# Attention scores of two heads as products over half of TensorE's rows, three products in place of four

## The chip, the cores and the metric

The kernel runs on one core of a Trainium2 chip. The metric is the device time of one execution in microseconds (us). A profiled execution gives the rows below; a core has TensorE (PE; its weight loads are PEld), VectorE (DVE), ScalarE (ACT), GpSimd (POOL) and SyncE (SP), and DMA queues that SyncE and ScalarE fill (SPq, ACTq).

## The reference

Two transformer-like layers follow each other over 2048 tokens of width 1024, all in float32. The part that the change touches is the attention of the first layer:

```python
p = jnp.einsum('bsd,de->bse', rmsnorm(x, norm1_g), w_in)     # u | dq dk dv | sq sk sv
# differential attention: 4 heads, each with two sets r of queries and keys of width 64
s = einsum('bqhrd,bkhrd->bhrqk', q, k) * 64 ** -0.5          # causal, blocks of 128 queries
p = softmax(where(mask, s, -inf))
out = (p[:, :, 0] - lam * p[:, :, 1]) @ v                    # v has width 128
# stick-breaking attention: 4 heads of width 64
z = einsum('bqhd,bkhd->bhqk', q, k) * 64 ** -0.5
a = where(mask, exp(log_sigmoid(z) + suffix_sums(log_sigmoid(-z))), 0)
out = a @ v
```

Around it stand a pooling branch, an output projection, a gated feed-forward layer, and a second layer (gated spatial mixing and retention) with its own projections. None of them changes.

## The kernel before

**Split numbers.** TensorE's fast 32-bit form (fp32r) keeps fewer bits than float32. So most operands are stored as two parts, high and low, with x = xh + xl. A projection is `product` (lines 1441 to 1444): three matmuls, high by high, high by low, low by high; low by low is left out. Transposes and the products with softmax weights use full float32.

**Order of the work.** The tokens are treated in four chunks of 512 (c = 0 to 3). `order_of_work` makes one list of steps; each engine's program walks through the list and issues its own part of each step, in that order, with semaphore waits between engines. Two generators make the list. `projections()` yields after each piece of projection or feed-forward work (0.7 to 2.9 us); `attention()` yields after each half step. A string of digits, `HALF_STEPS`, one digit for each of 1452 places, says how many half steps of attention are put behind each yield of the projections; the digits add up to 749. Steps that come later than the one that makes them are kept by `in_halves(n, fn)`, which runs them n half steps later.

**Scores.** In the attention a block x is one block of 128 queries by up to 512 keys, for a pair: the two sets r = 0, 1 of a differential head (j = 0 to 3), or two stick-breaking heads (j = 4, 5). There are 240 such pairs. `scores(c, x, r)` of the generator takes one of two PSUM banks (`sring`), issues the score step for one r, and, after r = 1, releases keys and queries and asks for the next loads (`load_ahead`). In the softmax heads each r has its half step: scores, `soft_max` on VectorE (mask where it is the last block, and a negated maximum), `soft_exp` on ScalarE. The bank is free again after `soft_exp` ("ex"). In the stick-breaking heads each r has two half steps: scores and three activations on ScalarE (`sb_logs`), and the scan on VectorE (`sb_scan`) one half step later, which frees the bank ("sz"); then the weights, the transposes (`turn`) 5 and the product with values (`weigh`) 7 half steps later.

On TensorE (`scores`, lines 1532 to 1542) one step is two matmuls over all 128 rows of the array. The keys lie in SBUF as high in partitions 0 to 63 and low in 64 to 127; the queries are stored twice, in both halves:

```python
pe.matmul(o, qq[:, 0, r, :], kk[:, r, 0:w], start=True, stop=False)
pe.matmul(o, qq[:, 1, r, :], kk[:, r, 0:w], start=False, stop=True)
```

The first is (high query) x (high + low key), the second (low query) x (high + low key): four partial products in two matmuls, of w = 128 to 512 columns.

**Stores and loads.** Queries and keys come from projections with 128 partitions, 64 for each r. `store_qk` makes high and low parts; `put_qk` (line 1756) writes them to the scratch tensors QS and KS with DMAs from ScalarE's queue, one for each part a and each r: four for a unit. `load_q` (line 2572) reads a tile of queries into QQ with two DMAs from SyncE, one for each half of the partitions; `load_k` (line 2557) reads a block of keys with one.

Of the kernel before, what the change touches and what calls it, by code (L numbers as in the profile page):

```python
# [20 lines left out]
CT = 512  # L21
# [188 lines left out]
def attention_cost(c):  # L210
# [4 lines left out]
HALF_STEPS = (  # L215
    "0000000000000000000000000000000000000000000000000000000000000000000000000000010000111121120202000201"
    "0100422022200001030001614242110110200310031121040380020010000010020100011000001202021000010000000002"
    "3121101100010000000020002013000020200101000001011001010000200020000002100010401102227000000000031000"
    "0001200201101100100012212000102201002000000000001010001300200101001010021112111011100011000002000011"
    "1000000100000000301042400001003010203110100000000100000000000010000000401010000020000011000001100020"  # L220
    "4020100000000010001201010010010000000000100100020000100000101101000010000000100002002002000002000200"
    "0000000100001100101001010110200200110202001101101002122003020100118000102120120000001002000001010010"
    "0000100100100100120120031110020002000000010200100200000100011120112111011100003000030110100010001012"
    "0000200220111100112210101000000010000000110020000120100260111010021010000110000001010001000000000010"
    "0000010001020000001000000200000000000010120200020000031001101001100010200001001010030103002011000010"
    "0001000010000200000000020001000000000000010000010101013102003100300020011000210001000020010012100010"
    "0001123000100220000001010002001000011000031001000000100010000222222111130050000010001120000100000100"
    "0200200201212200001000100200001110110010000200020010110000200000000001020000000100010100001100101210"
    "1020310101000000000010010001000001001000000000200010011110010120120000200001101022231011100020010110"
    "0000100020000200210010011002010110000100102110101317"  # L230
)
# [6 lines left out]
def order_of_work():  # L238
# [773 lines left out]
    def attention():  # L1012
# [63 lines left out]

        def scores(c, x, r):
            b, before = sring.take(("ex", x["x"], r) if x["j"] < 4 else ("sz", x["x"], r))
            do(("scores", c, x["x"], r, x["j"], x["qt"], x["kb"], x["w"], kslot[c, x["j"], x["kb"]],
                qslot[c, x["j"], x["qt"]], b, before))  # L1080
            if r:
                if x["qt"] == 3:
                    released["k"].append(("sc", x["x"], r))
                if x["last"]:
                    released["q"].append(("sc", x["x"], r))
                load_ahead()
            return b

# [44 lines left out]
        for c in range(NC):  # L1133
# [6 lines left out]
            def soft_exp(x, r):  # L1140
                m = x["g"] % 4
                s, before = pch.take(("tp", x["x"], 0) if r == 0 else ("cmb", x["x"]))
                x["p"].append(s)
                do(("soft_exp", x["x"], r, m, x["kb"], x["w"], x["b"][r], s, before, m_after[m]))
# [14 lines left out]
            for j in range(4):  # L1159
                for qt in range(4):  # L1160
                    tile = []
                    for kb in range(nc):
                        x = dict(j=j, qt=qt, g=4 * j + qt, kb=kb, w=CT if kb < c else 128 * qt + 128, first=kb == 0,
                                 last=kb == c, x=xid, p=[], b=[])
                        xid += 1
                        m = x["g"] % 4
                        for r in range(2):
                            x["b"].append(scores(c, x, r))
                            do(("soft_max", x["x"], r, m, x["kb"], x["w"], x["b"][r], x["last"], m_after[m]))
                            soft_exp(x, r)  # L1170
                            if r == 0:
                                tile.append(x)
                                if x["last"]:
                                    in_halves(2 * lag - 1 - early - 2 * c, lambda xs=tile: weigh_all(xs))
                                in_halves(2 * lag - early, lambda x=x: combine(x), True)
                                in_halves(2 * lag, lambda x=x: turn(x, 0, x["p"][0], ("cmb", x["x"])))
                                in_halves(2 * lag + 2, lambda x=x: weigh(c, x, 0, 128), True)
                            yield from half(softmax_cost(c, x["w"]) / 2)
# [6 lines left out]
            def sb_logs(x):  # L1185
                x["a"], before = aslot.take(("tp", x["x"], x["r"]))
                do(("sb_logs", x["x"], x["r"], x["w"], x["b"], x["a"], before))

            def sb_scan(x, carry):
                x["c"], cbefore = cslot.take(("sz", x["x"], x["r"]))  # L1190
                do(("sb_scan", x["x"], x["r"], x["w"], x["b"], x["a"], x["c"], cbefore, x["first"],
                    None if x["first"] else (carry["x"], carry["c"])))

            behind = {}
            for j in (4, 5):
                for qt in range(4):
                    for kb in range(nc)[::-1]:
                        for r in range(2):
                            x = dict(j=j, qt=qt, kb=kb, w=CT if kb < c else 128 * qt + 128, first=kb == c, last=kb == 0, x=xid, r=r)
                            x["b"] = scores(c, x, r)  # L1200
                            sb_logs(x)
                            in_halves(1, lambda x=x, carry=behind.get(r): sb_scan(x, carry))
                            in_halves(3, lambda x=x: do(("sb_weights", x["x"], x["r"], x["w"], x["a"])))
                            in_halves(5, lambda x=x: turn(x, x["r"], x["a"], ("ew", x["x"], x["r"])))
                            in_halves(7, lambda x=x: weigh(c, x, x["r"], 64), True)
                            behind[r] = x
                            for _ in range(2):
                                yield from half(sticks_cost(c, x["w"]) / 2)
                        xid += 1
# [39 lines left out]
def build(nc, I, const, out, scr):  # L1249
    with ExitStack() as ctx:  # L1250
# [17 lines left out]
        KVF = sbt("KVF", 8192)  # L1268
        QQ = sbt("QQ", 1536, FR)
        PP = sbt("PP", 5120)  # L1270
# [115 lines left out]
        def queries(s):  # L1386
            return QQ[:, 512 * s:512 * s + 512]

# [49 lines left out]
        def tensor_program(pe):  # L1438
# [93 lines left out]

            def scores(c, x, r, j, qt, kb, w, ks, q, b, before):
# [131 lines left out]
        def scalar_program(act):  # L1665
# [804 lines left out]
        def sync_program(sp):  # L2470
# [86 lines left out]
            def load_k(c, j, kb, s, after):  # L2557
                for e in after:
                    on.wait_ge(*e)
                sp.dma_start(keys_of(s).bitcast(F32), KS[j, kb, :, :, :].rearrange("p r t -> p (r t)")).then_inc(  # L2560
                    *landed(f"s_k{s}", ("k", c, j, kb)))
# [163 lines left out]
```

## Time and profile before

| | us |
|---|---|
| median of 3 runs | 3771.59 |
| lowest and highest run | 3767.28, 3772.35 |
| the profiled execution | 3769.78 |
| its span, first to last instruction | 3768.1 |
| TensorE busy | 3626.7 |
| VectorE, ScalarE, GpSimd busy | 1876.9, 1685.5, 794.9 |

The span is what the rows count from; 1.7 us lie around it. Matmuls overlap in the records: each one's duration reaches past the start of the next, so what a matmul costs is read from the distance of two starts. "Idle before" is the time in which the engine had nothing to do just before an instruction, with what ended it. TensorE's granted clock was 0.987 of its full 2.4 GHz on average.

### The profile page before, as it was taken

What the parts mean: (1) busy time and instruction counts of PE and PEld (TensorE: products, weight loads), DVE (VectorE), ACT (ScalarE), POOL (GpSimd) and SP (SyncE); (2) the same over time, 40 slices, a digit from 0 to 9 for tenths busy, and PEclk for the clock granted to TensorE, in tenths of its full rate; (3) what the DMA queues carried; (4) which work ended last, traced back from release to release, by engine and by line L of the source; (5) the groups of instructions that cost most, each with busy time, mean ns of one, the idle gap of its engine ahead of it and who ended that gap; (6) DMA issues with size and microseconds to landing.
All of it is one profiled execution on the core that took longest, in us unless ns stands there. A gap on an engine that the chain in (4) does not pass through costs nothing.

```text
span 3768.1 us, 51945 instructions
## 1 busy us (share of the span) xinstructions
PE 3626.7 (96%) x19752; PEld 3110.5 (83%) x19752; DVE 1876.9 (50%) x4056; ACT 1685.5 (45%) x3457; POOL 794.9 (21%) x704
## 2 busy tenths in 40 slices
PE   8998889999999999999999999999999999999998
PEld 7887878888777898888888988888878988888787
DVE  4345564545646745546645645334468752111443
ACT  4334644556655454445644444434456542111322
POOL 3443333444444331100011101111000000000100
PEclk9999999999999999999999999999999999999999
DMA  6877657677676667555454555445453465545454
GB/s 184 262 235 221 199 169 262 223 269 250 248 278 212 215 220 285 173 187 191 157 185 149 190 206 210 171 176 182 159 207 135 149 230 184 198 179 202 175 191 149
DMA packets 328202, 759.82 MB, mean 202 GB/s; under 512 B 53137, under 2 KB 212881, under 8 KB 271634
## 3 DMA queue, kind: packets, MB, share of 16 engines
q1 hardware_dynamic: 266898, 720.83, 54.8%
q10 hardware_dynamic: 61056, 35.67, 3.7%
q8 instruction: 158, 2.59, 0.3%
q14 instruction: 90, 0.74, 0.1%
HBM read 581.00 MB, written 175.39 MB: 201 GB/s over the span
## 4 chain that ended last, share of the span: by engine, by line
PE 81%; DVE 8%; ACT 4%; issue 2%; ACTq 2%; DMA 2%; POOL 0%; SPq 0%; DVEq 0%
PE PS L1442 22%; PE PS L1444 22%; PE PS L1443 22%; PE PS L1560 3%; PE PS L1550 3%; PE PS L1541 2%; PE PS L1542 2%; PE PS L1574 1%; PE PS L1520 1%; ACTq L1781 1%; DVE BIG L2030 1%; DVE PP L2176 1%; ACT BIG L1735 1%; DMA GB<-scratch_YS 1%; DVE PT L2133 0%
## 5 line engine op out<-in xcount | busy, mean ns | idle before, releaser
L1442 PE MATMUL PS<-BIG,WF 128*128 128x512 f32 (+1 forms) x1792 | 685.7, 383 | 7.0 <-DVE BIG L2030 5.3
L1444 PE MATMUL PS<-BIG,WF 128*128 128x512 f32 (+1 forms) x1792 | 674.7, 377 | 0.0
L1443 PE MATMUL PS<-BIG,WF 128*128 128x512 f32 (+1 forms) x1792 | 674.4, 376 | 0.0
L1442 PE MATMUL PS<-WF,BIG 128*128 128x256 f32 (+1 forms) x1888 | 648.7, 344 | 10.8 <-POOL WF L2429 5.8
L2429 POOL TENSOR_TENSOR WF<-RAW,WF 128x512 fp32r<-128x512 f32 x380 | 501.4, 1343 | 634.4 <-ACT WF L1680 634.3
L1444 PE MATMUL PS<-WF,BIG 128*128 128x256 f32 (+1 forms) x1888 | 633.5, 336 | 0.0
L1443 PE MATMUL PS<-WF,BIG 128*128 128x256 f32 (+1 forms) x1888 | 632.8, 335 | 0.0
L1442 PEld LDWEIGHTS PS<-WF,BIG 128*128 128x128 f32 x1888 | 362.1, 192 | 50.2 <-ACT BIG L1724 5.2
L1442 PEld LDWEIGHTS PS<-BIG,WF 128*128 128x128 f32 x1792 | 341.5, 191 | 68.2 <-ACT BIG L1735 3.3
L1444 PEld LDWEIGHTS PS<-BIG,WF 128*128 128x128 f32 x1792 | 340.9, 190 | 62.4
L1444 PEld LDWEIGHTS PS<-WF,BIG 128*128 128x128 f32 x1888 | 361.7, 192 | 36.9
L1443 PEld LDWEIGHTS PS<-WF,BIG 128*128 128x128 f32 x1888 | 362.4, 192 | 35.7 <-issue 2.2
L1443 PEld LDWEIGHTS PS<-BIG,WF 128*128 128x128 f32 x1792 | 341.5, 191 | 59.0 <-issue 0.3
L1789 ACT ACTIVATE PP<-PS,SM 128x512 f32<-128x512 f32 (+3 forms) x320 | 199.1, 623 | 350.7 <-DVE SM L2101 343.7
L2456 POOL TENSOR_TENSOR AT<-XS,AT 128x512 fp32r<-128x512 f32 x88 | 114.4, 1300 | 1113.6 <-ACT AT L1852 1113.6
L2101 DVE TENSOR_REDUCE SM<-PS 128x1 f32<-128x512 f32 (+3 forms) x320 | 193.4, 607 | 157.2 <-PE PS L1542 152.3
L1680 ACT ACTIVATE WF<-RAW 128x1024 fp32r<-128x1024 f32 x190 | 199.3, 1053 | 128.4 <-issue 104.8
L2190 DVE TENSOR_TENSOR XH<-PS,XH 128x512 f32<-128x512 f32 x224 | 151.2, 686 | 209.4 <-PE PS L1444 209.1
L1442 PE MATMUL PS<-WF,AT 128*128 128x512 f32 x584 | 236.1, 404 | 0.6 <-DVE XH L2190 0.5
L1443 PE MATMUL PS<-WF,AT 128*128 128x512 f32 x584 | 230.8, 395 | 0.0
L1444 PE MATMUL PS<-WF,AT 128*128 128x512 f32 x584 | 230.7, 395 | 0.0
L1852 ACT ACTIVATE AT<-XS 128x512 fp32r<-128x512 f32 x88 | 55.6, 632 | 380.3 <-DVE XS L2195 380.3
(230 smaller groups left out, 6277.4 us busy)
## 6 DMA issues: line engine op xcount, KB each, us to landing
WF<-scratch_WS SPq DMA_DIRECT2D x264, 1024.0 KB, 5.0
scratch_WS<-WF SPq DMA_DIRECT2D x110, 1024.0 KB, 6.7
W<-scratch_WS SPq DMA_DIRECT2D x66, 1024.0 KB, 5.0
RAW<-in_w_in SPq DMA_DIRECT2D x84, 512.0 KB, 4.4
KV<-scratch_KS SPq DMA_DIRECT2D x60, 512.0 KB, 5.8
QQ<-scratch_QS SPq DMA_DIRECT2D x192, 128.0 KB, 5.1
XH<-in_x SPq DMA_DIRECT2D x32, 512.0 KB, 6.4
scratch_QS<-STG ACTq DMA_DIRECT2D x96, 128.0 KB, 3.9
```

The source lines that it names most:

```text
L1442: pe.matmul(o, Ah, Bh, start=first, stop=False)
L1443: pe.matmul(o, Ah, Bl, start=False, stop=False)
L1444: return pe.matmul(o, Al, Bh, start=False, stop=last)
L1541: pe.matmul(o, qq[:, 0, r, :], kk[:, r, 0:w], start=True, stop=False)
L1550: m = pe.transpose(PS[6][:, 128 * i:128 * i + 128], src[:, 128 * i:128 * i + 128], ident)
L1560: m = pe.matmul(PS[7][:, 0:128], whole(s)[:, 128 * i:128 * i + 128], vv[:, i, :], start=first and i == 0, stop=last and i == w // 128 - 1, ...
L1680: act.activation(half_of(n)[0], rawp(n), ACT.Copy).then_inc(*inc("w_hi", ("w_hi", n)))
L1789: act.activation(probs(s)[:, 0:w], PS[4 + b][:, 0:w], ACT.Exp, bias=nm, accum_out=sm).then_inc(*inc("p_exp", ("ex", x, r)))
L2101: dve.tensor_reduce(nm, PS[4 + b][:, 0:w], AX, ALU.max, negate=True).then_inc(*inc("row_max", ("mx", x, r)))
L2190: dve.tensor_tensor(dst, PS[b][:, :], dst, ALU.add).then_inc(*inc("residual", ("res", u)))
L2429: pool.tensor_tensor(lo, rawp(n)[:, 512 * i:512 * i + 512], hi.bitcast(F32), ALU.subtract).then_inc(*inc("w_lo", ("w_lo", n, i)))
L2456: pool.tensor_tensor(lo, gated(s), hi.bitcast(F32), ALU.subtract).then_inc(*inc("act_lo", ("al", u)))
```

## The change

Keys and queries are stored whole: QS and KS hold 128 partitions (64 for each r) by part a (high, low), and each lands in SBUF in that form, once. A set r then lies in rows 64r to 64r + 63. One score step now makes both heads of a pair: three products for each (high by high, high by low, low by high), over 64 rows each, r = 0 and r = 1 in turn, into banks 4 and 5. It waits until both banks are free. In the softmax heads both `soft_max` steps follow at once, and `soft_exp` of r = 1 has the second half step as before. In the stick-breaking heads the scores of both stand in the first of four half steps, `sb_logs` of r = 0 with them, that of r = 1 one half step later (it was two), and the transposes and value products of r = 1 stand one half step later in turn. `put_qk` issues two DMAs a unit, `load_q` one. `HALF_STEPS` is a new string: 1452 digits, 749 half steps in all as before, with 36 digits of three or more where the old string has 43.

```diff
-        def scores(c, x, r):
-            b, before = sring.take(("ex", x["x"], r) if x["j"] < 4 else ("sz", x["x"], r))
-            do(("scores", c, x["x"], r, x["j"], x["qt"], x["kb"], x["w"], kslot[c, x["j"], x["kb"]],
-                qslot[c, x["j"], x["qt"]], b, before))
-            if r:
-                if x["qt"] == 3:
-                    released["k"].append(("sc", x["x"], r))
-                if x["last"]:
-                    released["q"].append(("sc", x["x"], r))
-                load_ahead()
-            return b
+        def scores(c, x):
+            read = "ex" if x["j"] < 4 else "sz"
+            before = ()
+            for r in range(2):
+                before += sring.take((read, x["x"], r))[1]
+            do(("scores", c, x["x"], x["j"], x["qt"], x["kb"], x["w"], kslot[c, x["j"], x["kb"]],
+                qslot[c, x["j"], x["qt"]], before))
+            if x["qt"] == 3:
+                released["k"].append(("sc", x["x"], 1))
+            if x["last"]:
+                released["q"].append(("sc", x["x"], 1))
+            load_ahead()
...
+                        scores(c, x)
                         for r in range(2):
-                            x["b"].append(scores(c, x, r))
-                            do(("soft_max", x["x"], r, m, x["kb"], x["w"], x["b"][r], x["last"], m_after[m]))
+                            if r == 0:
+                                for q in range(2):
+                                    do(("soft_max", x["x"], q, m, x["kb"], x["w"], q, x["last"], m_after[m]))
                             soft_exp(x, r)
...
-                            x["b"] = scores(c, x, r)
+                            if r == 0:
+                                scores(c, dict(x, last=kb == 0))
                             sb_logs(x)
                             in_halves(1, lambda x=x, carry=behind.get(r): sb_scan(x, carry))
                             in_halves(3, lambda x=x: do(("sb_weights", x["x"], x["r"], x["w"], x["a"])))
-                            in_halves(5, lambda x=x: turn(x, x["r"], x["a"], ("ew", x["x"], x["r"])))
-                            in_halves(7, lambda x=x: weigh(c, x, x["r"], 64), True)
+                            in_halves(5 + r, lambda x=x: turn(x, x["r"], x["a"], ("ew", x["x"], x["r"])))
+                            in_halves(7 + r, lambda x=x: weigh(c, x, x["r"], 64), True)
                             behind[r] = x
-                            for _ in range(2):
+                            for _ in range(3 if r else 1):
                                 yield from half(sticks_cost(c, x["w"]) / 2)
...
-        QQ = sbt("QQ", 1536, FR)
+        QQ = sbt("QQ", 768, FR)
...
-                kk = keys_of(ks).rearrange("p (r t) -> p r t", r=2)
-                qq = queries(q).rearrange("p (a r t) -> p a r t", a=2, r=2)
-                o = PS[4 + b][:, 0:w]
-                pe.matmul(o, qq[:, 0, r, :], kk[:, r, 0:w], start=True, stop=False)
-                pe.matmul(o, qq[:, 1, r, :], kk[:, r, 0:w], start=False, stop=True).then_inc(*inc("scored", ("sc", x, r)))
+                kk = keys_of(ks).rearrange("p (a t) -> p a t", a=2)
+                qq = queries(q).rearrange("p (a t) -> p a t", a=2)
+                for n, (qa, ka) in enumerate(((0, 0), (0, 1), (1, 0))):
+                    for r in range(2):
+                        rows = slice(64 * r, 64 * r + 64)
+                        m = pe.matmul(PS[4 + r][:, 0:w], qq[rows, qa, :], kk[rows, ka, 0:w], start=n == 0, stop=n == 2)
+                        if n == 2:
+                            m.then_inc(*inc("scored", ("sc", x, r)))
...
                 for a, src in enumerate(stage(s)):
-                    for r in range(2):
-                        rows = src[64 * r:64 * r + 64, :].bitcast(F32)
-                        if kind == "q":
-                            act.dma_start(QS[ft, 4 * c:4 * c + 4, :, a, r, :].rearrange("q d t -> d q t"),
-                                          rows.rearrange("d (q t) -> d q t", q=4)).then_inc(*landed(f"s_st{s}", ("qst", u)))
-                        else:
-                            act.dma_start(KS[ft, c, 64 * a:64 * a + 64, r, :], rows).then_inc(*landed(f"s_st{s}", ("qst", u)))
+                    if kind == "q":
+                        act.dma_start(QS[ft, 4 * c:4 * c + 4, :, a, :].rearrange("q d t -> d q t"),
+                                      src.bitcast(F32).rearrange("d (q t) -> d q t", q=4)).then_inc(*landed(f"s_st{s}", ("qst", u)))
+                    else:
+                        act.dma_start(KS[ft, c, :, a, :], src.bitcast(F32)).then_inc(*landed(f"s_st{s}", ("qst", u)))
...
-                for d in range(2):
-                    sp.dma_start(queries(s)[64 * d:64 * d + 64, :].bitcast(F32),
-                                 QS[j, 4 * c + qt, :, :, :, :].rearrange("d a r t -> d (a r t)")).then_inc(
-                                     *landed(f"s_q{s}", ("q", c, j, qt)))
+                sp.dma_start(queries(s).bitcast(F32), QS[j, 4 * c + qt, :, :, :].rearrange("d a t -> d (a t)")).then_inc(
+                    *landed(f"s_q{s}", ("q", c, j, qt)))
```

## Rows read from the trace of the kernel before

**Rows 1.** The page: busy time, share of the span and count of instructions of each engine.
```profile
PE 3626.7 (96%) x19752; PEld 3110.5 (83%) x19752; DVE 1876.9 (50%) x4056; ACT 1685.5 (45%) x3457; POOL 794.9 (21%) x704
```

**Rows 2.** Windows: stretch, its us, then each engine's busy us (count), TensorE clock, DMA share, GB/s.
```profile
0.00:620.00 620.00, 552.11 (x3308) 492.43 (x3308) 310.51 (x669) 277.05 (x585) 239.47 (x195) 0.96 0.72 215
620.00:3768.00 3148.00, 3074.60 (x16445) 2618.11 (x16444) 1566.42 (x3389) 1408.48 (x2873) 555.42 (x510) 0.99 0.56 199
```

**Rows 3.** The chain of waits, first 620 us: shares by line (ACTq is the issuing of DMAs).
```profile
by line: PE PS L1442 16.4%; PE PS L1443 16.2%; PE PS L1444 16.2%; ACTq L1781 6.5%; issue 3.7%; DMA KVF<-in_w_ada 2.6%; ACTq L1766 2.4%; PE PS L1520 1.9%; ACTq L1763 1.9%; DMA scratch_YS<-XH 1.7%; ACT WF L1680 1.5%; ACT BIG L1735 1.4%; POOL 
```

**Rows 4.** Groups by form, TensorE, L1541: count, busy us and mean ns, idle before.
```profile
L1541 PE MATMUL PS<-KV,QQ 128*128 128x512 f32 x336 | 146.9, 437 | 1.7 <-DVE PP L2179 1.1 <-ACT PP L1789 0.4
...
L1541 PE MATMUL PS<-KV,QQ 128*128 128x384 f32 x48 | 18.1, 378 | 1.5 <-DVE PP L2179 1.2 <-ACT PP L1789 0.2
...
L1541 PE MATMUL PS<-KV,QQ 128*128 128x256 f32 x48 | 15.4, 329 | 5.7 <-ACT PP L1789 4.1 <-DVE PP L2179 1.4
...
L1541 PE MATMUL PS<-KV,QQ 128*128 128x128 f32 x48 | 12.4, 262 | 4.7 <-DMA QQ<-scratch_QS 2.8 <-ACT PP L1789 1.9
```

**Rows 5.** Timeline, TensorE, a score step of 512 columns: start us, us, instruction.
```profile
3021.76 0.39 PE L1541 MATMUL PS<-KV,QQ 128*128 128x512 f32 x1
3021.99 0.40 PE L1542 MATMUL PS<-KV,QQ 128*128 128x512 f32 x1
3022.23 0.28 PE L1442 MATMUL PS<-WF,BIG 128*128 128x256 f32 x1
```

**Rows 6.** Timeline, TensorE, two score steps of 256 and 384 columns.
```profile
310.53 0.28 PE L1541 MATMUL PS<-KV,QQ 128*128 128x256 f32 x1
310.65 0.28 PE L1542 MATMUL PS<-KV,QQ 128*128 128x256 f32 x1
...
1028.94 0.33 PE L1541 MATMUL PS<-KV,QQ 128*128 128x384 f32 x1
1029.11 0.34 PE L1542 MATMUL PS<-KV,QQ 128*128 128x384 f32 x1
```

**Rows 7.** Timeline, TensorE, a score step of 128 columns and what follows.
```profile
887.01 0.22 PE L1541 MATMUL PS<-KV,QQ 128*128 128x128 f32 x1
...
887.18 0.45 PE L1442 MATMUL PS<-WF,AT 128*128 128x512 f32 x1
887.47 0.40 PE L1443 MATMUL PS<-WF,AT 128*128 128x512 f32 x1
```

**Rows 8.** Timeline, weight loads of the same step.
```profile
887.01 0.19 PEld L1542 LDWEIGHTS PS<-KV,QQ 128*128 128x128 f32 x1
887.12 0.19 PEld L1442 LDWEIGHTS PS<-WF,AT 128*128 128x128 f32 x1
```

**Rows 9.** Timeline, TensorE: transpose, scores behind it; four merged transposes, first start to last end.
```profile
350.41 0.27 PE L1550 MATMUL PS<-CB,PP 128*128 128x128 f32 x1
350.44 0.48 PE L1541 MATMUL PS<-KV,QQ 128*128 128x512 f32 x1
350.75 0.40 PE L1542 MATMUL PS<-KV,QQ 128*128 128x512 f32 x1
...
3000.44 0.60 PE L1550 MATMUL PS<-CB,PP 128*128 128x128 f32 x4
```

**Rows 10.** DMA issues of three lines: count, ns min/median/max, first and last start us.
```profile
L1763 ACTq DMA_DIRECT2D scratch_QS<-STG x96: 582/643/1194, 41.8 to 587.7; - x96
...
L1766 ACTq DMA_DIRECT2D scratch_KS<-STG x96: 452/619/1863, 72.4 to 599.2; - x96
...
L2576 SPq DMA_DIRECT2D QQ<-scratch_QS x192: 444/597/2241, 280.1 to 2864.5; - x192
```

**Rows 11.** Waits of TensorE before L1541: us in total, times, longest us.
```profile
PE PS L1541 <- ACT PP L1789: 6.6, 8, 3.6
...
PE PS L1541 <- DVE PP L2179: 3.7, 4, 1.2
```

**Rows 12.** Groups of instructions: the reduction of soft_max on VectorE.
```profile
L2101 DVE TENSOR_REDUCE SM<-PS 128x1 f32<-128x512 f32 (+3 forms) x320 | 193.4, 607 | 157.2 <-PE PS L1542 152.3
```

More of the change, by code:

```diff
@@ L215 @@
 HALF_STEPS = (
[L216 to L230, printed above, removed]
+    "0000000000000000000000000000000000000000000000000000000000000000000000000000000001103022011201010101"
@@ new lines @@
+    "0202211022222010b10030012103010304010000010200010400021431312000100100200001001200002020000200000131"
+    "3020101110001010000101002111111021100000001000010011101000100300010100020222201091003110000101010100"
+    "0011100000010000100201021012011020020000011100001011000001100010200100101022020210100100011000100001"
+    "1001000010000110000234004022000110100050011000000100001001010100001000002002000000100121100000000110"
+    "0020000000000100011201002000010100000000000100000001101002000020000211020020000001110101100000000000"
@@ new lines @@
+    "0001010110001021001001000100010000001200120202010003010101021002131700001020020000130000100000100110"
+    "0100000111000120023012011211002000110000001200000000100110011030211121010202010100001010000101001000"
+    "0000100200202002301031011000001000000000100200010110000211103121211020001100200001000010000000000011"
+    "1100020001000000100000101000000100010020020000000000002000000001000000000010102001000202021010020000"
+    "2101200020010120010010110000000102000010200200020200010000010020022000100101111101200100001020000000"
@@ L231 @@
+    "2002220101100020121001010120200200001011100100100000000010010121100110400111031000010100200000020010"
+    "1030100120100300000000000010000012000100000012000101111030010101100000000020000101000001002000110110"
+    "0221120000200020000000000001000000000000101000010010001110001021101300011010101200220200111000101200"
+    "1000100002001011100010020200300010010002010012002219"
 )
@@ L1143, in soft_exp @@
                 x["p"].append(s)
-                do(("soft_exp", x["x"], r, m, x["kb"], x["w"], x["b"][r], s, before, m_after[m]))
+                do(("soft_exp", x["x"], r, m, x["kb"], x["w"], r, s, before, m_after[m]))
                 if r and x["last"]:
@@ L1163, in attention @@
                         x = dict(j=j, qt=qt, g=4 * j + qt, kb=kb, w=CT if kb < c else 128 * qt + 128, first=kb == 0,
-                                 last=kb == c, x=xid, p=[], b=[])
+                                 last=kb == c, x=xid, p=[])
                         xid += 1
                         m = x["g"] % 4
+                        scores(c, x)
                         for r in range(2):
-                            x["b"].append(scores(c, x, r))
-                            do(("soft_max", x["x"], r, m, x["kb"], x["w"], x["b"][r], x["last"], m_after[m]))
+                            if r == 0:
+                                for q in range(2):
+                                    do(("soft_max", x["x"], q, m, x["kb"], x["w"], q, x["last"], m_after[m]))
                             soft_exp(x, r)
@@ L1186, in sb_logs @@
                 x["a"], before = aslot.take(("tp", x["x"], x["r"]))
-                do(("sb_logs", x["x"], x["r"], x["w"], x["b"], x["a"], before))
+                do(("sb_logs", x["x"], x["r"], x["w"], x["r"], x["a"], before))
             def sb_scan(x, carry):
                 x["c"], cbefore = cslot.take(("sz", x["x"], x["r"]))
-                do(("sb_scan", x["x"], x["r"], x["w"], x["b"], x["a"], x["c"], cbefore, x["first"],
+                do(("sb_scan", x["x"], x["r"], x["w"], x["r"], x["a"], x["c"], cbefore, x["first"],
                     None if x["first"] else (carry["x"], carry["c"])))
@@ L1386, in queries @@
         def queries(s):
-            return QQ[:, 512 * s:512 * s + 512]
+            return QQ[:, 256 * s:256 * s + 256]
         def turned(s):
@@ L1531, in pool_mix, with scores @@
                 m.then_inc(*inc("pool_mixed", ("pm", c, f)))
-            def scores(c, x, r, j, qt, kb, w, ks, q, b, before):
+            def scores(c, x, j, qt, kb, w, ks, q, before):
                 for e in before:
@@ L2559, in load_k @@
                     on.wait_ge(*e)
-                sp.dma_start(keys_of(s).bitcast(F32), KS[j, kb, :, :, :].rearrange("p r t -> p (r t)")).then_inc(
+                sp.dma_start(keys_of(s).bitcast(F32), KS[j, kb, :, :, :].rearrange("p a t -> p (a t)")).then_inc(
                     *landed(f"s_k{s}", ("k", c, j, kb)))
@@ L2718 @@
     scr = {}
-    for name, shape in (("QS", [6, 16, 64, 2, 2, 128]), ("KS", [6, NC, 128, 2, CT]), ("VS", [2, NC, 128, 4, 2, 128]), ("VW", [4, NC, 128, 4, 128]),
+    for name, shape in (("QS", [6, 16, 128, 2, 128]), ("KS", [6, NC, 128, 2, CT]), ("VS", [2, NC, 128, 4, 2, 128]), ("VW", [4, NC, 128, 4, 128]),
                         ("US", [2, 128, S + 16]), ("YS", [S, D]), ("GP", [1, D]), ("GWS", [128, 4, 128]), ("WS", [SPLIT - KEPT, 128, 2048]), ("TB", [2, 128, 1024])):
```

## The prediction

> **What bounds the kernel now.** I read the page's busy times first. TensorE is busy for 3626.7 of 3768.1 us, so 141 us are left in which it does nothing [rows 1]. The windows then say where these are: 68 us lie in the first 620 us, where the projections are made and stored, and 73 us in the 3148 us behind them, in which TensorE is 98% busy [rows 2]. There the time is the sum of the products' issue times, and an operation is worth what it takes of that stream. The chain of waits of the first 620 us shows what TensorE waits for: the DMA issues of ScalarE stand on it, 6.5% for the values' stores (L1781), 2.4% and 1.9% for the keys' and queries' (L1766, L1763) [rows 3].
>
> **Scores, the term that matters.** The groups by form give the counts. L1541 is the first product of a score step of one head; there are 336 of 512 columns and 48 each of 384, 256 and 128, and L1542 has as many [rows 4]. So 240 pairs of heads: 168 of 512 columns and 24 of each other width. The mean durations there overlap and aren't the cost; the cost is the distance between starts. At 512 columns the starts are 3021.76, 3021.99, 3022.23: 0.23 us a product [rows 5]. At 384 they are 0.17 apart, at 256 0.12 [rows 6]. At 128 columns L1541 and L1542 take 0.17 us together, but the next product then stands 0.29 us ahead of its successor and not 0.23, so a head costs 0.23 [rows 7]. The weight loads explain that: at this width the loads follow each other by 0.11 us (887.01, 887.12) [rows 8]. Four products a pair then cost 0.92, 0.68, 0.48 and 0.46 us, and all scores cost 168 x 0.92 + 24 x (0.68 + 0.48 + 0.46) = 193 us.
>
> The change issues six products a pair, three for each head, each over 64 rows, the two heads in turn. No row shows a 64-row product, so I bound a couple of them from both sides. Lower end: both stream at once and the couple costs what one product does. Upper end: they follow each other, and it costs two. I take the lower end, since the 0.23 us are the time in which one product's columns pass through its rows, and the two of a couple use other rows and another bank; the upper end is a rival. The loads matter too: six instead of four. If loads stay 0.11 us apart, a couple can't cost less than 0.22 us. So a pair costs 3 x 0.23 = 0.69 at 512 columns and 0.66 at the others: 168 x 0.69 + 72 x 0.66 = 163 us, 30 less than now. If loads of the two halves also overlap, the couples cost 0.23, 0.17, 0.12 and 0.11, in all 116 + 3 x 24 x 0.40 = 145 us, 48 less. I take 30, because 0.11 is what rows show of loads, and keep 48 for the range.
> The page "TensorE: Matmul & The Clock Gate" of the Trainium skill (Part 3: Packing small matmuls) says that products on different row groups run concurrently, their starts some 4 ns apart. No row here shows it; by it the couple costs its lower end.
>
> **Entering and leaving the half-row form.** Each pair stands alone between products over 128 rows, so the form changes 480 times. Lower end: nothing, and a gain is excluded, as the stream can't run closer than it does. Upper end: the array empties first, which costs the difference between a product's duration and its distance to the next, 0.39 - 0.23 = 0.16 us [rows 5]; 480 x 0.16 = 77 us. The nearest row is another change of form, from the transposes of full fp32 to the first score product. Four transposes reach 0.60 us from the first start to the last end, and one alone lasts 0.27, so they stand 0.11 apart. The last one starts at 350.41, L1541 0.03 us behind it, and L1542 at 350.75: 0.34 us for both, just what they cost apart (0.11 + 0.23). So that change costs nothing [rows 9]. I take 0 and keep 0.16.
>
> **Stores and loads of queries and keys.** Each stored unit of queries or keys had four issues on ScalarE's queue and has two: 96 of 192 go, at medians of 0.643 and 0.619 us, 61 us of ScalarE's queue in the first 620 us [rows 10]. The same bytes are written. On the chain these lines hold (2.4% + 1.9%) x 620 = 27 us [rows 3]; half is 13 us. That is one end; nothing is the other, since weights and L1781 may be late next. I take 7. Query loads drop from 192 issues to 96 of the same size, so half the bytes; they sit on SyncE's queue, where TensorE waited for one only, 2.8 us [rows 4, 10]: nothing. Keys keep size and count. Both loads are asked for half a step sooner, ahead of the weights' loads that stood there; the two queues lose more issues than that moves.
>
> **Order of the work.** Before, each head's score waited for its own bank; now the step waits until both are read, and behind it on TensorE stand the projection products. The second exp is issued one half step ahead of the next pair's scores, where it had two. TensorE now waits 6.6 us for the exp and 3.7 us for the stick-breaking subtraction in front of L1541 [rows 11]. The chain of a pair gets longer by one reduction, 0.61 us, as both reductions come ahead of the second exp [rows 12]; what stands behind the second one on VectorE (combines, evictions) moves back by as much once, and forward by as much a half step later. It is hidden as long as projections stand between; in the new string 36 places hold three or more half steps, so 36 x 0.61 = 22 us is the upper end, 0 the lower. I take 5, half of today's 10 again. For the stick-breaking heads the second log and scan stay two half steps ahead of the next scores: nothing. The later places for turning and weighing (one half step for the second head) and the new string, of the same 749 half steps, move work and add none: nothing, between -10 and +10. DVE and ScalarE have 50% and 45% [rows 1] and don't become the bound.
>
> Sum: -30 - 7 + 5 = -32 us against the profiled execution's 3769.8 us, which stands 1.8 us under the median of the runs, 3771.6. So 3739.6, say 3740 us.
>
> **Rivals.** A difference of 0.2%, 7.5 us, is about what a measurement of this kernel can tell from no change.
> 1. The array empties at each change of form. Place: in front of the first and behind the last product of each of the 240 pairs. At 0.16 us a change: -32 + 77 = +45, 3817 us; if the load behind it (0.19 us long [rows 8]) is bare too, 480 x 0.35 = 168, +136, 3908 us. It decides early: above (32 + 7.5)/480 = 0.082 us a change the kernel is slower, under (32 - 7.5)/480 = 0.051 still faster. For it: isolated pairs, the most changes possible. Against it: the free change of form in [rows 9], though there the rows in use stay the same.
> The page "TensorEngine Tiling (Array Packing)" of the Trainium skill (Key Properties) states this rule: changing the tiling mode drains the TensorE. No row shows its price; it is why this rival gets a quarter.
> 2. The change doesn't do what it says: the halves don't run together. Six products in a row cost 168 x 1.38 + 24 x (1.02 + 0.72 + 0.66) = 289 us, 96 more than now; with -7 and +5 that is 3866 us. For it: nothing in the trace runs two products at once. Against it: neither rows nor banks are shared.
> 3. A change of form at 0.051 to 0.082 us, or waits at their upper end with a small price: the gain is given back, 3764 to 3779 us.
> 4. Loads of both halves overlap: -48 - 13 = -61 at best, 3711 us; this is the lower end of my forecast's own range.
>
> **How the numbers follow.** My forecast, 3710 to 3764 us: 0.53, and 0.03 for below it. Rival 3: 0.09. Rival 1: 0.25. Rival 2: 0.10. Faster by over 0.2%: 0.56; within: 0.09; slower: 0.35, all of rivals 1 and 2. The range must reach into rival 1: 3710 to 3840 leaves out rival 2, about a fifth of rival 1 (the bare load) and 0.03 below, some 0.18. The forecast's own range stands beside it because both signs hold much.
>
> **What the profile would show.** Right: the two products of a couple start within hundredths of a us, couples 0.23 apart at 512 columns, the first product behind a pair starting 0.69 to 0.71 us after the pair's first; 19,752 matmuls become 20,232; the issues of L1763 and L1766's successors 48 each; the idle time outside the first 620 us near 73 us. Rival 1 would show a gap of 0.1 us or more on both sides of a pair, with couples still together. Rival 2 would show six starts 0.23 apart. Waits of TensorE for the exp above 30 us would mean that I priced the shared release too low. The prediction is wrong if time goes elsewhere than to the score steps.

## The result, and the profile after

| | before | after |
|---|---|---|
| median of 6 runs | 3771.69 | 3759.20 |
| lowest and highest | 3767.28, 3773.21 | 3750.49, 3762.33 |
| profiled execution | 3769.78 | 3750.49 |

The ratio is 0.9961, 95% interval 0.9951 to 0.9971: 15 us less by the ratio, 12.5 by the medians. The forecast was 32 us less. The profiled execution of after is the fastest of its six, so its trace flatters the change by some 9 us. Below, a ratio r stands for (r - 1) x 3771.7 us. Each experiment ran on a chip together with runs of the kernel before, so ratios to it are compared and not medians. A difference of two such ratios is good to some 5 us.

Busy times of the changed kernel, to be held against [rows 1], then its two windows against [rows 2]:

```profile
PE 3644.2 (97%) x20232; PEld 3056.2 (82%) x20232; DVE 1882.4 (50%) x4056; ACT 1683.6 (45%) x3457; POOL 805.1 (21%) x704
```

```profile
0.00:620.00 620.00, 564.25 (x3418) 495.83 (x3418) 319.45 (x683) 281.63 (x591) 246.97 (x198) 0.97 0.67 214
620.00:3748.00 3128.00, 3079.91 (x16818) 2560.38 (x16814) 1562.99 (x3373) 1401.94 (x2867) 558.11 (x506) 1.00 0.55 196
```

TensorE has 17.5 us more to do, 3644.2 for 3626.7, where I expected some 30 less. It idles 104.5 us in place of 141: 56 in place of 68 in the first 620 us, 48 in place of 73 behind. The time that was gained lies in the waits, and the score products themselves cost more, not less.

A score step of 512 columns shows why they cost more, TensorE and then its weight loads:

```profile
1926.72 0.39 PE L1448 MATMUL PS<-BIG,WF 128*128 128x512 f32 x1
1926.95 0.39 PE L1449 MATMUL PS<-BIG,WF 128*128 128x512 f32 x1
1927.27 0.96 PE L1549 MATMUL PS<-KV,QQ 64*128 64x512 f32 x6
1928.17 0.50 PE L1447 MATMUL PS<-BIG,WF 128*128 128x512 f32 x1
1928.51 0.39 PE L1448 MATMUL PS<-BIG,WF 128*128 128x512 f32 x1
```

```profile
1926.73 0.19 PEld L1449 LDWEIGHTS PS<-BIG,WF 128*128 128x128 f32 x1
1927.27 0.53 PEld L1549 LDWEIGHTS PS<-KV,QQ 64*128 64x128 f32 x6 [0.35 <-issue]
1928.16 0.19 PEld L1447 LDWEIGHTS PS<-BIG,WF 128*128 128x128 f32 x1 [0.36 <-issue]
```

Read the starts. L1448 to L1449 is 0.23 us, the usual distance. From L1449 to the first half-row product it is 0.32. The six products last until L1447 starts at 1928.17: 0.90 us, where I had 0.69. L1447 itself is followed after 0.34 us, not 0.23. From L1449 to L1448 that is 1.56 us for five product times (1.14), so 0.42 more, 0.21 for each of the two changes of form. The loads tell the cause. Between full-row products the load of the next product starts with the product in front of it, as at 1926.73. The first half-row load starts only at 1927.27, with its own product, and the load engine was idle for 0.35 us. Leaving is the same: L1447's load starts at 1928.16, though the last couple has run for a while. Over the kernel the load engine idled 45.6 us in front of half-row loads with nothing to wait for, 216 times 0.21:

```profile
L1549 PEld LDWEIGHTS PS<-KV,QQ x1440: 182/184/334, 288.3 to 3013.9; 64*128 64x128 f32 x180
...
  issue: 45.6, 216
```

The Trainium skill's page "TensorEngine Tiling (Array Packing)" (Key Properties) says that a change of tiling mode drains the engine; the trace agrees that each change costs, with 0.21 us for one. It doesn't show the array empty: the ends of products are modelled, and by the records L1449 ends (1926.95 + 0.39) behind the start of the first half-row load.

The couples do run together. In a narrower window only the first couple of the step above is seen:

```profile
1927.27 0.50 PE L1549 MATMUL PS<-KV,QQ 64*128 64x512 f32 x2
```

From the first start to the last end the two take 0.50 us, as long as a window that holds only the first gives for that one alone, so they start together. The loads of a step of 128 columns:

```profile
316.11 0.41 PEld L1549 LDWEIGHTS PS<-KV,QQ 64*128 64x128 f32 x6 [0.17 <-issue]
316.59 0.19 PEld L1447 LDWEIGHTS PS<-BIG,WF 128*128 128x128 f32 x1
```

Six loads take 0.41 us from the first start to the last end, and one alone 0.19; so the three couples of loads stand 0.11 apart. All six products and the change behind them pass in 0.48 us (316.11 to 316.59), where six loads 0.11 apart would take 0.66. The first four loads of the 512-column step in a window of their own:

```profile
1927.27 0.30 PEld L1549 LDWEIGHTS PS<-KV,QQ 64*128 64x128 f32 x4 [0.35 <-issue]
```

From the first start to the last end they take 0.30 us, and one load alone 0.19, so four loads start within 0.11. The two halves' loads run together as well. That is the end of the prediction's bounds that gives 145 us, not 163. Part 3 of "TensorE: Matmul & The Clock Gate" of the Trainium skill, on products of different row groups that run concurrently, agrees with the trace.

What TensorE waited for in front of the scores, against [rows 11]:

```profile
PE PS L1549 <- DMA QQ<-scratch_QS: 5.7, 1, 5.7
...
PE PS L1549 <- ACT PP L1796: 3.2, 3, 2.1
```

The stick-breaking subtraction is gone from the list and the exp has halved; one wait for queries has grown from 2.8 to 5.7 us. The shared release of both banks cost nothing with this string.

### The profile page after: what moved, and what is told of

Its sections match the earlier page's. It is cut to its first block, busy times and chain, and to the rows that moved or that the text cites. A ratio compares the mean times of both kernels' runs of the same rounds, so it can differ in the third digit from the quotient of the medians.

```text
span 3748.7 us, 52844 instructions
## 1 busy us (share of the span) xinstructions
PE 3644.2 (97%) x20232; PEld 3056.2 (82%) x20232; DVE 1882.4 (50%) x4056; ACT 1683.6 (45%) x3457; POOL 805.1 (21%) x704
## 4 chain that ended last, share of the span: by engine, by line
PE 87%; DVE 5%; ACT 3%; DMA 2%; issue 1%; ACTq 1%; POOL 1%; SPq 0%; DVEq 0%
PE PS L1447 24%; PE PS L1449 23%; PE PS L1448 23%; PE PS L1549 5%; PE PS L1559 3%; PE PS L1569 3%; PE PS L1583 2%; PE PS L1525 1%; DMA GB<-scratch_YS 1%; DVE BIG L2037 1%; ACTq L1788 1%; POOL WF L2436 1%; ACT BIG L1744 0%; DMA KVF<-in_w_ada 0%; PE PS L1645 0%
## 5 line engine op out<-in xcount | busy, mean ns | idle before, releaser
L1447 PE MATMUL PS<-BIG,WF 128*128 128x512 f32 (+1 forms) x1792 | 690.0, 385 | 10.7 <-DVE BIG L2037 9.3
L1449 PE MATMUL PS<-BIG,WF 128*128 128x512 f32 (+1 forms) x1792 | 673.8, 376 | 0.0
L1448 PE MATMUL PS<-BIG,WF 128*128 128x512 f32 (+1 forms) x1792 | 673.5, 376 | 0.0
L1447 PE MATMUL PS<-WF,BIG 128*128 128x256 f32 (+1 forms) x1888 | 656.2, 348 | 14.1 <-POOL WF L2436 9.1
L1449 PE MATMUL PS<-WF,BIG 128*128 128x256 f32 (+1 forms) x1888 | 632.5, 335 | 0.0
L1448 PE MATMUL PS<-WF,BIG 128*128 128x256 f32 (+1 forms) x1888 | 632.3, 335 | 0.0
L1447 PEld LDWEIGHTS PS<-WF,BIG 128*128 128x128 f32 x1888 | 361.6, 192 | 74.1 <-issue 24.3
L1447 PEld LDWEIGHTS PS<-BIG,WF 128*128 128x128 f32 x1792 | 340.9, 190 | 84.2 <-issue 17.9
L1449 PEld LDWEIGHTS PS<-WF,BIG 128*128 128x128 f32 x1888 | 361.3, 191 | 36.4
L1449 PEld LDWEIGHTS PS<-BIG,WF 128*128 128x128 f32 x1792 | 340.2, 190 | 61.6
L1448 PEld LDWEIGHTS PS<-WF,BIG 128*128 128x128 f32 x1888 | 362.2, 192 | 33.1 <-issue 2.7
L1448 PEld LDWEIGHTS PS<-BIG,WF 128*128 128x128 f32 x1792 | 340.8, 190 | 56.5 <-issue 0.2
L1447 PE MATMUL PS<-WF,AT 128*128 128x512 f32 x584 | 240.3, 412 | 0.0
L2140 DVE TENSOR_TENSOR PT<-PS,PT 128x512 fp32r<-128x512 f32 (+3 forms) x160 | 97.5, 609 | 276.7 <-ACT PT L1809 276.0
L1449 PE MATMUL PS<-WF,AT 128*128 128x512 f32 x584 | 230.8, 395 | 0.0
```

The costliest lines, as they stand in the source:

```text
L1447: pe.matmul(o, Ah, Bh, start=first, stop=False)
L1448: pe.matmul(o, Ah, Bl, start=False, stop=False)
L1449: return pe.matmul(o, Al, Bh, start=False, stop=last)
```

## The experiments

I had three questions: what is the change of form worth in time, what are the stores worth, and where did 37 us of idle time go. "..." in a code cut stands for lines left out.

**Changes of form taken out.** Changed kernel with three full-row products a pair, which leaves out the separate scores of the two heads:

```diff
                 for n, (qa, ka) in enumerate(((0, 0), (0, 1), (1, 0))):
-                    for r in range(2):
-                        rows = slice(64 * r, 64 * r + 64)
-                        m = pe.matmul(PS[4 + r][:, 0:w], qq[rows, qa, :], kk[rows, ka, 0:w], start=n == 0, stop=n == 2)
...
+                    m = pe.matmul(PS[4 + (n > 0)][:, 0:w], qq[:, qa, :], kk[:, ka, 0:w], start=n < 2, stop=n != 1)
...
```

> Changed kernel, but each pair's three products run over all 128 rows (both heads summed, so the scores are other numbers): the same 512, 384, 256 or 128 columns stream three times and the form never changes. Theory A (each of the 480 changes of form takes 0.20 us out of TensorE's stream and is paid in full): 480 x 0.20 = 97 us less than the changed kernel, some 3662 us. Theory B (a good part of it is hidden under waits that end later anyway): 30 to 60 us less, 3700 to 3730 us.

Measured: ratio 0.9743 (0.9729 to 0.9756), 97 us less than the kernel before and 82 less than the changed one. Theory A, a little short: 82/480 = 0.17 us a change is paid of the 0.21 that the starts show. By the two profiles TensorE's busy time falls by 86 us (3644.2 to 3558.5) and not by 97, so even in its stream a change is worth 0.18 on average. And 11 of these come back as waits: TensorE idles 116 us there (a span of 3674.4 less 3558.5 busy), for 104.5 in the changed kernel.

**Twice as many changes of form.** The middle couple as one product over 128 rows:

```diff
                 for n, (qa, ka) in enumerate(((0, 0), (0, 1), (1, 0))):
+                    if n == 1:
+                        pe.matmul(PS[4][:, 0:w], qq[:, qa, :], kk[:, ka, 0:w], start=False, stop=False)
+                        continue
                     for r in range(2):
...
```

> Changed kernel with the middle couple of each pair replaced by one product over all 128 rows (it mixes both heads into head 0's bank, so the scores are other numbers): as many columns streamed one after the other, but four changes of form a pair instead of two. Theory A (each change costs 0.17 to 0.20 us of stream, wherever it stands): 480 x 0.17 to 0.20 = 82 to 96 us more than the changed kernel, 3840 to 3855 us. Theory B (the price is one of entering from and leaving to other work, such as a switch of operands or banks, and not of the form): within 15 us of 3759.

Measured: ratio 1.0166 (1.0149 to 1.0183), 77 us more than the changed kernel, 0.16 a change; just under what theory A asked, and far from theory B. The timeline of one pair:

```profile
1921.42 0.39 PE L1449 MATMUL PS<-BIG,WF 128*128 128x512 f32 x1
1921.74 0.51 PE L1552 MATMUL PS<-KV,QQ 64*128 64x512 f32 x2
1922.17 0.49 PE L1548 MATMUL PS<-KV,QQ 128*128 128x512 f32 x1
1922.60 0.50 PE L1552 MATMUL PS<-KV,QQ 64*128 64x512 f32 x2
1923.03 0.50 PE L1447 MATMUL PS<-W,AT 128*128 128x512 f32 x1
1923.37 0.40 PE L1448 MATMUL PS<-W,AT 128*128 128x512 f32 x1
```

Couple, product, couple stand 0.43 us apart, 0.20 over one product's time at each border. No semaphore is waited for between the products of one pair, so the price isn't that of a wait in front of the step either. It is that of the form and stands wherever it changes.

**Four full-row products in the new order.** Order and string of the changed kernel; QS, KS, `put_qk`, `load_q` and the products of the kernel before, both heads in one step:

```diff
...
+                for r in range(2):
+                    o = PS[4 + r][:, 0:w]
+                    pe.matmul(o, qq[:, 0, r, :], kk[:, r, 0:w], start=True, stop=False)
+                    pe.matmul(o, qq[:, 1, r, :], kk[:, r, 0:w], start=False, stop=True).then_inc(*inc("scored", ("sc", x, r)))
```

> Order and string of the changed kernel (both heads in one half step), with layout, stores, loads and four full-row products of the kernel before. Theory A: scores cost 193 us in place of 145 + 97 = 242, so 49 us less than the changed kernel, and up to 15 us more for the DMA issues: 3710 to 3725 us, faster than both kernels. Theory B (changes of form mostly hidden, 40 us paid): 193 against 185, so 3765 to 3780 us.

Measured: ratio 0.9888 (0.9874 to 0.9902), 42 us faster than the kernel before and 28 faster than the changed one. Theory A, some 5 us above its span. The order and its string alone are the gain; the half-row products take part of it back. Only a part of this gain is idle time. In the profiles the same 19,752 products are busy 3604.6 us for 3626.7 before, 22 us less, and TensorE idles 124 us for 141, 17 less. The mean granted clock was 0.990 for 0.987; 0.3% of the busy time is 11 us by my estimate. No run takes the rest of the 22 apart.

**Four stores again.** Changed kernel, `put_qk` with its inner loop over r:

```diff
+                    for r in range(2):
+                        rows = slice(64 * r, 64 * r + 64)
-                        act.dma_start(KS[ft, c, :, a, :], src.bitcast(F32))
+                            act.dma_start(KS[ft, c, rows, a, :], src[rows, :].bitcast(F32))
...
```

(and the queries alike).

> Changed kernel with four stores a unit in place of two (the form of the products stays). As priced in the prediction: 7 us more than the changed kernel, 3766 us. Rival, the issues on ScalarE are what the first 620 us wait for: 13 to 25 us more, 3772 to 3784 us, and the idle time of TensorE in that stretch back to about 68 us. Rival, nothing: 3759 us.

Measured: ratio 0.9986 (0.9977 to 0.9994), 9 us more than the changed kernel. The halved stores are worth 9, give or take 5; I had said 7. They show in the first 620 us. TensorE is busy there for 555 us, so it idles 65 us, where it idled 68 in the kernel before and 56 in the changed one:

```profile
0.00:620.00 620.00, 555.14 (x3347) 487.31 (x3347) 300.87 (x661) 273.26 (x574) 238.66 (x192) 0.96 0.70 209
```

With four stores in both, half-row products stand at 0.9986 and full-row ones at 0.9888: the form of the products costs 37 us (one query load in place of two is in it too).

**Order against string.** Three kernels: the changed kernel with the old string; the four-full-row kernel with the old string; the kernel before with the new string. The edit is `HALF_STEPS` alone.

> Changed kernel with the string of places of the kernel before. If the new string is what lowered the idle time: 15 to 35 us more than the changed kernel, 3775 to 3795 us. If the order within a pair or the DMAs did it: within 5 us of 3759.

> Both heads in one half step, with four full-row products, the kernel before's layout and DMAs, and its string. Theory A (the waits of the old string come with the shared release of both banks, whatever the products' form): far slower than the kernel before, 3880 to 3930 us. Theory B (they come with the half-row products): 3765 to 3790 us.

> Kernel before with the changed kernel's string of places and nothing else. Theory A (a string is fitted to one order of steps, and the new one helps only its own): 15 to 100 us slower than the kernel before. Theory B (the new string is the better one for any order): 3745 to 3765 us.

| four full-row products, four stores | old string | new string |
|---|---|---|
| one head a step | 0 | +7 us (1.0018; 1.0008 to 1.0027) |
| both heads in one step | +147 us (1.0391; 1.0376 to 1.0407) | -42 us (0.9888) |

The changed kernel with the old string was at 1.0460 (1.0443 to 1.0476), 174 us slower than before; I had expected 35 at most over 3759. The waits have nothing to do with the half rows, as the full-row products show them as well. The first, of the changed kernel with the old string; below it those of the full-row kernel with that string:

```profile
PE PS L1549 <- DVE PP L2186: 59.9, 28, 5.1
PE PS L1549 <- ACT PP L1796: 28.3, 22, 4.2
```

```profile
PE PS L1548 <- DVE PP L2186: 58.9, 27, 5.1
...
PE PS L1548 <- ACT PP L1796: 26.5, 20, 5.0
```

The line that waits is the score step, and what it waits for is the last reader of the second bank: the stick-breaking subtraction, 59 us against 3.7 in [rows 11]. TensorE's mean granted clock was 0.977 and 0.975 in these two, for 0.987 before, and that is a second part of the price: in the full-row kernel, of 148 us more in the profiled span, 104 are idle time (245 for 141) and 44 are the same products being busy longer (3671.1 for 3626.7). For the kernel before with the new string theory B is out and theory A's 15 us weren't reached either; a string is fitted to its order, but this misfit is small (+7 us).

**Which heads.** Old string, four full-row products, both heads in one step in only one kind of attention:

```diff
-        def scores(c, x):
+        def scores(c, x, rs=(0, 1)):
...
-                            if r == 0:
-                                scores(c, dict(x, last=kb == 0))
+                            scores(c, x, (r,))
```

(shown: the stick-breaking heads keep their old half steps, while the softmax heads make both scores at once; the second run has it the other way round).

> Four full-row products, string, layout and DMAs of the kernel before; both heads in one half step in the softmax heads only. Theory A (the waits of the old string come from the stick-breaking heads, whose second log and scan have two half steps instead of three ahead of the next scores): within 30 us of 3773. Theory B (they come from the softmax heads, where the second exp is the last thing in front of the next scores): over 3850 us. The two add up to the 147 us of both together.

> The other half: both heads in one half step, with the later turns, in the stick-breaking heads only. Theory A: most of the 147 us, over 3880 us. Theory B: within 60 us of 3773.

Measured, two runs of each: 1.0070 (1.0049 to 1.0090), 26 us, and 1.0309 (1.0289 to 1.0330), 117 us; they add up to 143 of the 147. Theory A. The waits divide in the same way: for the exp 26.3 us in the first, for the subtraction 58.7 in the second. In the stick-breaking heads the second head's scan now stands two half steps ahead of the next scores that need its bank, where it had three; I had written that it stays at two. That this distance makes the waits is argued from what TensorE waited for: the second run moves the logs and the turns as well.

**One head after the other.**

```diff
-                for n, (qa, ka) in enumerate(((0, 0), (0, 1), (1, 0))):
-                    for r in range(2):
+                for r in range(2):
+                    for n, (qa, ka) in enumerate(((0, 0), (0, 1), (1, 0))):
```

> Changed kernel with the three products of head 0 ahead of the three of head 1, not in turn. Theory A (products on different halves run together whenever they are neighbours in the queue, only the third and fourth here): five product times in place of three, 2/3 x 145 = 97 us more than the changed kernel, 3855 us. Theory B (without the turn none runs together): 145 us more, 3904 us. Theory C (the queue lets the second head overtake, and all run together): 3759 us.

Measured: ratio 0.9965 (0.9953 to 0.9978), the changed kernel's time. The timeline of a pair:

```profile
1930.12 0.39 PE L1449 MATMUL PS<-BIG,WF 128*128 128x512 f32 x1
1930.44 0.97 PE L1549 MATMUL PS<-KV,QQ 64*128 64x512 f32 x6
1931.34 0.50 PE L1447 MATMUL PS<-BIG,WF 128*128 128x512 f32 x1
```

In a window that ends at 1930.50 the first two of the six are seen alone:

```profile
1930.44 0.51 PE L1549 MATMUL PS<-KV,QQ 64*128 64x512 f32 x2
```

From the first of the six to the next full-row product it takes 0.90 us, as in the changed kernel. The first two start within 0.01 us of each other, though the program has two products of the first head there. The trace doesn't say which head a product belongs to; but two products over the same rows don't start together anywhere else in these timelines, so the second must be the other head's, which stands three places further back. All three couples still ran together. Theory C.

**The version that the runs point to.** The changed kernel's order, string, scratch layout and two stores, with four full-row products; the loads put the parts in place:

```diff
-                sp.dma_start(keys_of(s).bitcast(F32), KS[j, kb, :, :, :].rearrange("p a t -> p (a t)")).then_inc(
-                    *landed(f"s_k{s}", ("k", c, j, kb)))
+                for a in range(2):
+                    sp.dma_start(keys_of(s)[64 * a:64 * a + 64, :].bitcast(F32).rearrange("d (r t) -> d r t", r=2),
+                                 KS[j, kb, :, a, :].rearrange("(r d) t -> d r t", r=2)).then_inc(*landed(f"s_k{s}", ("k", c, j, kb)))
```

(queries alike, one load for each half of the partitions).

> The version that the runs point to: order, string, scratch layout and two stores a unit of the changed kernel, but loads that put the parts where four full-row products want them (two loads for a block of keys, two for a tile of queries). Against the run with four stores and four full-row products (3731 us) the halved stores should give 5 to 10 us: 3721 to 3726 us. Rival, the 60 more key loads and smaller pieces cost what the stores give: 3728 to 3735 us.

Measured: ratio 0.9872 (0.9857 to 0.9887), 48 us less than the kernel before and 34 less than the changed one; inside the expected 3721 to 3726. It is 6 us better than with four stores, though those two intervals overlap. Against the run with three full-row products (0.9743) it stands 49 us higher, close to the price of a fourth product a pair, 193 - 145 = 48 by the counts (its loads also come in more pieces). This is the fastest of the kernels that compute everything.

**Turns one half step earlier.** The same with `in_halves(5, ...)` and `in_halves(7, ...)` for both heads.

> The version with two stores and four full-row products (3724.6 us), with the transposes and value products of the second stick-breaking head one half step earlier, where the kernel before had them. Theory A (the later turns are a part of what makes the new order work, since both heads share one bank for transposes): 10 to 40 us more, 3735 to 3765 us. Theory B (they are incidental; the string and the shared score step do it): within 5 us of 3724.6.

Measured: ratio 1.0587 (1.0569 to 1.0605), 221 us slower than the kernel before and 270 slower than the version above. Neither theory had such a size; A has the direction. The waits of TensorE:

```profile
PE PS L1557 <- DVE PT L2138: 50.3, 34, 3.5
PE PS L1548 <- DVE PP L2184: 36.6, 28, 2.2
PE PS L1557 <- DVE PP L2132: 31.6, 12, 10.4
```

L1557 is the transpose of the probabilities. Both heads share one bank for it, and L2138, which makes the low part on VectorE, is the last reader of that bank; so the second head now asks while the first's is still being read. In the kernel before, the two turns stood two half steps apart; the one-step delay of the change keeps that distance, now that the second head's logs come a half step sooner. I had called the delay worth nothing. Of the 272 us by which the profiled span stands over that of the version above, some 184 are idle time (302 for 119) and 89 are busy time of as many products, at a mean granted clock of 0.973 for 0.991.

## Why the prediction missed

The sign was right and the time lies in the range, but of the 32 us forecast only 15 came, and they came from another place than the forecast said. By its steps:

- **Now**: TensorE's stream is the bound. Held: 86 us of busy time taken out gave 82 us of time by the ratios (74 between the two profiled executions).
- **Scores**, taken at -30: the couples held. The loads overlap, so the other end, 145 us, was the right one: 48 less, not 30.
- **Changes of form, taken at 0**: this step failed. It was the cost of rival 1, at 0.20 to 0.21 us of stream and 0.16 to 0.17 us of time each, over my upper end for an empty array alone (0.16) and under the one with a bare load (0.35). The nearest row, transposes in front of a score step [rows 9], changes the data form but keeps all rows in use. There the load of the score product starts with the transpose at 350.41, ahead of its own product at 350.44 (line below). It was the wrong neighbour: what I should have asked is whether the weight load may still go ahead.
- **Stores**: 7 said, 9 measured, which the intervals don't tell apart.
- **Order and string, taken at +5**: this step failed too, and in the other direction, -42. The prediction priced the new order by itself and called the string neutral. It also read the stick-breaking scan as staying two half steps ahead of the next scores, where it had three. With the old string the order costs 147 us, far above my upper end of 22; with its own it gains 42. I counted places with three or more half steps, and not how far the last reader of a bank stands from the next scores.

```profile
350.41 0.19 PEld L1541 LDWEIGHTS PS<-KV,QQ 128*128 128x128 f32 x1
```

With what the runs gave, and the counts for the couples: -42 (order and string) - 9 (stores) - 48 (couples and loads) + 82 (changes of form) = -17, against -15. That the sign was right is luck: with the order at the +5 that the prediction gave it, the same sum is +30, a slower kernel. Rival 1 had the price of the changes nearly right, 77 us for 82, and its time, 3817 us, wrong by the order's 47 and the loads' 18. Whether its mechanism, an array that empties, is the one isn't shown; shown is that the load isn't made ahead, and the price. Rival 2, products one after the other, did not happen.

The product part as a whole, -48 + 82 = +34, agrees with the 37 us between the two kernels with four stores.

What stays open: whether a string searched for the one-head order would give as much as the new pair does. The runs show that order and string belong together, not which of them holds the 42 us. Nor do they show why the same products are busy 22 us less with the new pair, beyond the 0.3% of granted clock.

## What to carry to other kernels

Half-row products pay only where enough couples stand between two changes of form: here three couples in place of four products of 512 columns save 0.23 us, and the two changes around them cost 0.34 of time (2 x 0.17). By my estimate from these two numbers, two such steps in a row would be the least that pays; no run tried it. When a step's order changes, price it together with the placement that it will get, by the distance from the last reader of each shared buffer to its next writer. Count the clock into the price of a wait: where TensorE idled 104 us more, its mean granted clock was 0.975 for 0.987, and the same products were busy 44 us longer. And a change that wins as a whole should be taken apart: its best part here was one that the layout didn't need.

## What the runs showed of the hardware

- A weight load isn't made ahead when the number of rows in use changes from 128 to 64 or back: 0.20 to 0.21 us between starts for each change where nothing hides it, and 0.16 to 0.17 us of kernel time.
- Products of the two halves start within 0.01 us of each other, and so do their loads; couples of loads follow each other by 0.11 us, as single full-row loads do (six loads in 0.41 us, the last of them 0.19 long).
- Products of the second half overtake: with one head's three products ahead of the other's in the program, the six still took 0.90 us.
- More idle time came with a lower granted clock: 0.987 at 141 us of idle time, 0.975 at 245, 0.973 at 302.
